# Splitting the second layer's down projection into high and low parts

## What was changed

The units of `dn1` are now split as in the first layer, in four pairs of `w_hi`, `w_lo` buffers, three units ahead of their use; the raw units land in eight slots instead of sixteen. The squared activations of `up1` are stored as high and low parts beside each other, 2 x 136 columns. Each block is multiplied by a matmul of `w_hi` with all 272 columns and one of `w_lo` with the 136 high columns. The two halves of the result are added by VectorE when the output tile is read.

```diff
+U_N = AT["dn1", 0, 0]
+NARROW_RAW, NARROW_PARTS = 8, 4
...
+NARROW = {AT["up1", FF // P - 7 + 2 * m, 0]: U_N + m for m in range(NARROW_PARTS)}
+NARROW |= {U_N + m - NARROW_PARTS + 1: U_N + m for m in range(NARROW_PARTS, NU - U_N)}
...
-            in_turn(("h1", [P, FF // P, OW], F32)),
+            in_turn(("h1", [P, FF // P, 2 * OW], F32R)),
...
+                def narrow_unit(u):
+
+                    kind, j, p = UNITS[u]
+                    key = (kind, j, 0)
+                    wh, wl = w_hi[narrow_part(u)], w_lo[narrow_part(u)]
+                    pe.wait_ge(wlo, split_count(u))
+                    if p == 0:
+                        begin(key)
+                    for k in range(KT):
+                        kt = 8 * p + k
+                        if j == 0:
+                            pe.wait_ge(h_lo_done, FF // P + kt + 1)
+                        ws = slice(k * P, (k + 1) * P)
+                        pe.matmul(bank(BANK[key], 0, 2 * OW), wh[:, ws], h1[:, kt, :], start=kt == 0, stop=False, skip_group_check=True)
+                        ins = pe.matmul(bank(BANK[key], 0, OW), wl[:, ws], h1[:, kt, 0:OW], start=False, stop=kt == FF // P - 1, skip_group_check=True)
+                    if p < 3:
+                        ins.then_inc(part_done, 1)
+                    else:
+                        ins.then_inc(*ps.filled(key))
...
+                def convert_narrow(u):
+
+                    act.wait_ge(*narrow_arrived(u))
+                    act.wait_ge(*narrow_part_left(u))
+                    act.copy(w_hi[narrow_part(u)][:, :], narrow_raw(u)[:, :]).then_inc(whi, 1)
...
-                        act.activation((h_hi if kind == "up0" else h1)[:, j, :], to, ACT.Square).then_inc(h_hi_done, 1)
-                        if kind == "up0":
-                            if j >= 2:
-                                act.wait_ge(h_lo_done, j - 1)
-                            act.activation(relu2[:, j % 2, :], to, ACT.Square).then_inc(squared, 1)
+                        act.activation(h_hi[:, j, :] if kind == "up0" else h1[:, j, 0:OW], to, ACT.Square).then_inc(h_hi_done, 1)
+                        if n >= 2:
+                            act.wait_ge(h_lo_done, n - 1)
+                        act.activation(relu2[:, j % 2, 0:hi - lo], to, ACT.Square).then_inc(squared, 1)
...
+                def convert_narrow(u):
+
+                    dve.wait_ge(whi, split_count(u))
+                    s = narrow_part(u)
+                    dve.tensor_tensor(w_lo[s][:, :], narrow_raw(u)[:, :], w_hi[s][:, :].bitcast(F32), ALU.subtract).then_inc(wlo, 1)
...
+                    if kind == "dn1":
+                        link(ins)
+                        ins = dve.tensor_tensor(y[:, j, 0:W], y[:, j, 0:W], bank(BANK[key], W, 2 * W), ALU.add)
...
+                    if UNITS[u][0] == "up1":
+                        dve.wait_ge(squared, FF // P + f + 1)
+                        dve.wait_ge(h_hi_done, FF // P + f + 1)
+                        dve.tensor_tensor(h1[:, f, OW:2 * OW], relu2[:, f % 2, 0:OW], h1[:, f, 0:OW].bitcast(F32), ALU.subtract).then_inc(h_lo_done, 1)
+                        return
```

More of the change, by code:

```diff
@@ L588, in program @@
         plain_in = [sem(f"plain_in{i}") for i in range(NF)]
+        narrow_in = [sem(f"narrow_in{i}") for i in range(NARROW_RAW)]
         whi, wlo, xhi, xlo, part_done, filled = (sem(n) for n in ("whi", "wlo", "xhi", "xlo", "part_done", "filled"))
@@ L648, in plain_left, with split_count, narrow_at, narrow_raw @@
             return [used_up(U_F - HL0 - HL_EXT + (i - RAW0 - RAW_EXT) // 2)]
+        def split_count(u):
+            return U_F + u - U_N + 1
+        def narrow_at(u):
+            return (u - U_F) % NARROW_RAW
+        def narrow_raw(u):
+            return raw[(raw_slot(U_F) + narrow_at(u)) % (RAW0 + RAW_EXT)]
+        def narrow_raw_left(u):
+            if u - NARROW_RAW >= U_N:
+                return [(wlo, split_count(u - NARROW_RAW)), (whi, split_count(u - NARROW_RAW))]
+            return [used_up(max(v for v in range(U_F, U_N) if (v - U_F) % NF == narrow_at(u)))]
+        def narrow_arrived(u):
+            return narrow_in[narrow_at(u)], 16 * ((u - U_N) // NARROW_RAW + 1)
+        def narrow_part(u):
+            return part_slot(U_F - HL0 - HL_EXT + (u - U_N) % NARROW_PARTS)
+        def narrow_part_left(u):
+            m = u - U_N
+            if m >= NARROW_PARTS:
+                return used_up(u - NARROW_PARTS)
+            at = RAW0 + RAW_EXT + 2 * m
+            return used_up(max(v for v in range(U_F, U_N) if (v - U_F) % NF in (at, at + 1)))
         def plain_arrived(u):
@@ L660, in plain_moving @@
                 return res[:, k, own_cols(1)]
-            if kind == "dn1":
-                return h1[:, k, :]
             return c_mix[:, k, 0:OW]
@@ L813, in load @@
                 def load(u):
+                    if u >= U_N:
+                        for left, n in narrow_raw_left(u):
+                            sp.wait_ge(left, n)
+                        sp.dma_start(narrow_raw(u)[:, :], a["w"][u]).then_inc(narrow_arrived(u)[0], 16)
+                        return
                     if u >= U_F:
@@ L916, in operand_ready @@
                         pe.wait_ge(*ps.free(("c_out", k // 4)))
-                    elif kind == "dn1":
-                        pe.wait_ge(h_hi_done, FF // P + k + 1)
+                def narrow_unit(u):
[16 more added lines that the diff above has]
+                        ins.then_inc(*ps.filled(key))
                 def plain_unit(u):
                     kind, j, p = UNITS[u]
-                    key, down = (kind, j, 0), kind == "dn1"
+                    key = (kind, j, 0)
                     W = MW + 2 if kind in ("ck", "cv") else OW + 2 if kind == "up1" else OW
                     pe.wait_ge(*plain_arrived(u))
-                    if p == 0 or not down:
-                        begin(key)
+                    begin(key)
                     if kind in SHIFTED:
@@ L930, in plain_unit @@
                     for k in range(KT):
-                        kt = 8 * p + k if down else k
                         if (kind, j) in (("ck", 0), ("up1", 0)) and k == KT - 1:
@@ L934, in plain_unit @@
                         if j == 0:
[L935 to L941, removed]
+                            operand_ready(kind, k)
+                        ins = pe.matmul(bank(BANK[key], 0, W), plain(u)[:, k * P:(k + 1) * P], plain_moving(kind, k),
+                                        start=k == 0, stop=k == KT - 1, skip_group_check=True)
+                    ins.then_inc(*ps.filled(key))
                 def gate():
@@ L1314, in _ @@
                         else:
-                            (v_unit if UNITS[s][0] in V_KINDS else plain_unit if s >= U_F else t_unit)(s)
+                            (v_unit if UNITS[s][0] in V_KINDS else narrow_unit if s >= U_N else plain_unit if s >= U_F else t_unit)(s)
                     elif isinstance(s, tuple):
@@ L1676, in _ @@
                                 convert(s)
+                            if s in NARROW:
+                                convert_narrow(NARROW[s])
                             if kind not in ("up1", "cv"):
@@ L2097, in add_residual @@
                     dve.wait_ge(*ps.full(key))
-                    dve.scalar_tensor_tensor(out=y[:, j, 0:W], in0=res[:, j, at:at + W], scalar=ALPHA, in1=bank(BANK[key], 0, W),
-                                             op0=ALU.mult, op1=ALU.add).then_inc(*ps.drained(key))
+                    ins = dve.scalar_tensor_tensor(out=y[:, j, 0:W], in0=res[:, j, at:at + W], scalar=ALPHA, in1=bank(BANK[key], 0, W),
+                                                   op0=ALU.mult, op1=ALU.add)
+                    if kind == "dn1":
+                        link(ins)
+                        ins = dve.tensor_tensor(y[:, j, 0:W], y[:, j, 0:W], bank(BANK[key], W, 2 * W), ALU.add)
+                    ins.then_inc(*ps.drained(key))
                 def hidden_low(u):
                     f = UNITS[u][1]
+                    if UNITS[u][0] == "up1":
+                        dve.wait_ge(squared, FF // P + f + 1)
+                        dve.wait_ge(h_hi_done, FF // P + f + 1)
+                        dve.tensor_tensor(h1[:, f, OW:2 * OW], relu2[:, f % 2, 0:OW], h1[:, f, 0:OW].bitcast(F32), ALU.subtract).then_inc(h_lo_done, 1)
+                        return
                     dve.wait_ge(squared, f + 1)
@@ L2154, in correct @@
                     if kind == "up1" and j >= 2:
+                        dve.wait_ge(squared, FF // P + j - 1)
                         dve.wait_ge(h_hi_done, FF // P + j - 1)
@@ L2313, in _ @@
                             if j == FF // P - 1:
+                                hidden_low(s)
+                        if kind == "up1":
+                            if j >= 2:
+                                hidden_low(s - 2)
+                            if j == FF // P - 1:
+                                hidden_low(s - 1)
```

## The computation

```python
def sq_relu_mlp(x, w_up, w_down):
    return jnp.square(jax.nn.relu(x @ w_up)) @ w_down      # D_MODEL 1024, D_FF 4096

# last step of a layer, ALPHA = (2 * DEPTH) ** 0.25
x = layer_norm(ALPHA * x + sq_relu_mlp(x, w_up[layer], w_down[layer]), g, b)
```

## Baseline

| | |
|---|---|
| time, median of 3 runs | 887.24 us (885.63 to 888.11) |
| profiled execution | 888.35 us, span 886.6 us on the slowest core |
| TensorE busy | 852.9 us (96%), granted clock 0.988 on this core |
| VectorE, ScalarE, GpSimd busy | 483.8 us, 366.4 us, 131.2 us |
| `up1`, second up projection | about 755 to 815.5 us |
| `dn1`, second down projection | 815.5 to 875.1 us, 512 matmul records of 128x136 |
| after it | LayerNorm and stores to 886.6 us; a 136-wide VectorE add there takes 0.30 us |

### Profiler output for the unedited kernel

The page is one execution under the profiler, slowest core; times in us unless marked ns, Lnnn a source line. Parts: engine busy times, 40 slices in busy tenths (PEclk is TensorE's granted clock), DMA queues, the critical chain, the costliest instruction groups (busy, mean ns, idle before and its releaser), DMA issues. The chain is left out here.

```text
span 886.6 us, 17398 instructions; the slowest of 8 cores (879.2 to 886.6 us)
## 1 busy us (share of the span) xinstructions
PE 852.9 (96%) x7182; PEld 818.7 (92%) x7182; DVE 483.8 (55%) x993; ACT 366.4 (41%) x719; POOL 131.2 (15%) x167
## 2 busy tenths in 40 slices
PE   5999999999999999999899999999999989999995
PEld 5999998999999999998679899999999868999995
DVE  4255114766675553346776888885665583333223
ACT  4322224221345862243564588784443253443001
POOL 1100400123331010013301400000122422000012
PEclk9999999999999999999999999999999999999998
DMA  8372325102132132333915556656465943888820
GB/s 265 104 215 108 141 95 149 48 25 72 48 119 72 49 96 75 93 103 104 315 64 190 191 168 177 180 168 211 156 199 155 341 137 127 270 276 281 280 99 26
DMA packets 35071, 132.83 MB, mean 150 GB/s; under 512 B 4452, under 2 KB 5604, under 8 KB 34384
## 3 DMA queue, kind: packets, MB, share of 16 engines
q1 hardware_dynamic: 32528, 119.68, 42.1%
q0 software_dynamic: 2464, 12.04, 4.4%
HBM read 128.75 MB, written 9.77 MB: 156 GB/s over the span
## 5 line engine op out<-in xcount | busy, mean ns | idle before, releaser
L1866 DVE TENSOR_TENSOR w_lo<-w_raw,w_hi 128x1024 fp32r<-128x1024 f32 x123 | 165.1, 1349 | 123.2 <-ACT w_hi L1343 122.1
L1343 ACT CAST w_hi<-w_raw 128x1024 fp32r<-128x1024 f32 x123 | 128.6, 1049 | 157.6 <-PE ps L898 83.9
L979 PE MATMUL ps<-w_hi,x_hi 128*128 128x256 f32 (+1 forms) x416 | 118.5, 285 | 9.8 <-DVE x_lo L2266 9.8
L980 PE MATMUL ps<-w_lo,x_hi 128*128 128x256 f32 (+1 forms) x416 | 118.2, 284 | 0.0
L981 PE MATMUL ps<-w_hi,x_lo 128*128 128x256 f32 (+1 forms) x416 | 118.0, 284 | 0.0
L896 PE MATMUL ps<-x_hi,w_hi 128*128 128x264 f32 (+3 forms) x352 | 109.5, 311 | 0.5 <-DVE w_lo L1866 0.5
L897 PE MATMUL ps<-x_lo,w_hi 128*128 128x264 f32 (+3 forms) x352 | 108.7, 309 | 0.0
L898 PE MATMUL ps<-x_hi,w_lo 128*128 128x264 f32 (+3 forms) x352 | 108.6, 308 | 0.0
L979 PEld LDWEIGHTS ps<-w_hi,x_hi 128*128 128x128 f32 (+1 forms) x416 | 78.6, 189 | 10.2 <-issue 10.1
L981 PEld LDWEIGHTS ps<-w_hi,x_lo 128*128 128x128 f32 (+1 forms) x416 | 78.5, 189 | 0.0
L980 PEld LDWEIGHTS ps<-w_lo,x_hi 128*128 128x128 f32 (+1 forms) x416 | 78.5, 189 | 0.0
(11 more groups left out here) (402 smaller groups left out, 1864.9 us busy)
## 6 DMA issues: line engine op xcount, KB each, us to landing
w_raw<-in_w SPq DMA_DIRECT2D x165, 512.0 KB, 4.1
w_hi_plain<-in_w SPq DMA_DIRECT2D x20, 512.0 KB, 4.9
w_lo_plain<-in_w SPq DMA_DIRECT2D x20, 512.0 KB, 5.0
x_raw<-in_x SPq DMA_DIRECT2D x8, 516.0 KB, 12.3
out_cache<-in_cache SPq DMA_DIRECT2D x8, 512.0 KB, 5.1
kc<-in_kc POOLq DMA_DIRECT2D x1, 2304.0 KB, 11.2
vc<-in_vc POOLq DMA_DIRECT2D x1, 2304.0 KB, 21.7
out_cache<-in_cache SPq DMA_DIRECT2D x3, 672.0 KB, 6.2
```

What stands on the lines that cost most here:

```text
L979: pe.matmul(out, xh, wh[:, k, :], start=kt == 0 and (i == 1 if tiles[0] == "near0" and i < 2 else i % 2 == 0), stop=False, skip_group_chec ...
L980: pe.matmul(out, xh, wl[:, k, :], start=False, stop=False, skip_group_check=True)
L1343: act.copy(w_hi[part_slot(v)][:, :], raw[raw_slot(v)][:, :]).then_inc(whi, 1)
L1866: dve.tensor_tensor(w_lo[s][:, :], raw[raw_slot(v)][:, :], w_hi[s][:, :].bitcast(F32), ALU.subtract).then_inc(wlo, 1)
```

## On the chip

Run time stayed within half a per cent, up by 0.39%.

The changed kernel takes 890.68 us (median of 10 runs, 889.71 to 893.25) against 887.14 us (885.63 to 889.21) for the kernel before: a ratio of 1.0039, 95% interval 1.0028 to 1.0050, or +3.5 us. The interval's lower end lies just inside what the prediction counts as no change (within 0.3%). The profiled execution took 889.69 us.

What follows compares the result with a forecast made beforehand. TensorE was taken as the limit in the second down projection. Pairs (0 to +2.8 us), the final add (about 0.3 us) and perhaps a little at the start summed to +0.3 to +3.5 us: 888.8 us predicted, range 877 to 894.

Steps and rivals of the forecast that it cites:

- the pairs: Second down projection, TensorE: each wide-plus-narrow matmul pair costs 232 to 243 ns against 232, adding 0 to 2.8 us over 256.
- the slope of three load durations: TensorE weight loads of 114, 134 and 189 ns for 40, 64 and 128 columns: 0.85 ns a column beside a fixed 80.
- the narrow matmul's own weights: Second down projection: loading the 136-column matmul's weights, not its 57 ns stream, was taken as its limit, 107 to 118 ns.
- The rival that the narrow matmul runs at a lower column rate: Second down projection: narrow matmul at a quarter of the column rate, 227 ns, pair 352, kernel 918 us; no own chance given.
- conversions should stay off the path: Second down projection: 1.05 us on ScalarE and 1.35 on VectorE a unit fit beside TensorE's 1.9, three units ahead.
- The dependent add: At the kernel's end: one more dependent add lies on the path, about 0.3 us.
- The added low parts of the activations: Up projection: this extra work fits into VectorE's idle time there; no time added.
- little more at the start: At the start: perhaps a small extra cost beside the add at the end; no size given.
- The fast rival: Second down projection: loads hidden under both streams, pair 193 ns, kernel 10 us less, 877 us; faster overall had 0.26.

## Afterwards

### Why the prediction was right in its direction and 1.9 us short

The prediction was 888.8 us, from 877 to 894, with slower as likely as no change (0.37 each) and faster at 0.26. Measured were 890.68 us and a ratio of 1.0039 (1.0028 to 1.0050): slower, and in the range. The measured +3.5 us lies at the upper edge of its sum, +0.3 to +3.5 us, and one of its steps failed. That the total still fell inside is partly luck: the sum allowed the pairs up to 2.8 us, they took 1.3, and the rest of that allowance covered most of 1.9 us that it had put at nothing.

In short: the load of the high weights took back the whole gain of the saved columns (pairs at 236.5 ns instead of about 190), and TensorE's waits for split weights made about half of the loss (1.9 us).

**The main cause, why a quarter fewer columns gave nothing.** A pair of one-pass matmuls (272 and 136 columns) costs 236.5 ns start to start against 231.5 ns for the full-precision matmul that it replaced, +1.3 us over 256. By its columns alone it should be near 190: 170 ns for 408 columns at 2.4 GHz, and some 10 ns a matmul, as the first layer's 264-column matmuls cost 121 ns for 110 ns of columns. What fills the gap is the load of the next block's high weights, which has only the 136-column stream to hide under: with 64 instead of 128 columns of high weights, and every moving column kept, the pair fell to 190 ns; with 64 instead of 136 moving columns in the narrow matmul it stayed at 237, the wide record standing 34 ns longer (370 against 336) instead. The prediction put this term at 0 to +2.8 us from the slope of three load durations, and that held. The Trainium skill, "TensorE: Matmul & The Clock Gate", section "LDWEIGHTS (loading the stationary operand)", gives columns / 1.2 ns for a load, which is 107 ns for 128 columns. The trace agrees in the slope: a load of 128 columns lasted 191 ns and one of 64 columns 138 ns, 0.83 ns a column, with about 85 ns in both records that don't grow with the columns.

**Whose load it is was said wrongly.** The prediction blamed the narrow matmul's own weights. With those halved the pair stayed at 236 ns although each load was 53 ns shorter: they load under the 272-column stream, which hides them. The size came out right because both matmuls load 128 columns.

**The rival that the narrow matmul runs at a lower column rate** (918 us at a quarter of it) fell: with 64 moving columns instead of 136 the pair stayed at 237 ns.

**The failed step: "conversions should stay off the path".** It compared 1.05 us on ScalarE and 1.35 us on VectorE a unit with 1.9 us of TensorE, averages of single operations, and left out VectorE's work at each tile's end (1.9 us) and the order in which the two engines take their work. At each tile's end ScalarE stood 3.8 us at a square that needs VectorE's result, with the next casts behind it, and VectorE then stood 1.32 us for the first cast. That loop takes 7.88 us a tile, TensorE 7.57. With the square moved behind the cast and nothing else, VectorE's wait fell to 0.19 us, the waits for split weights went away, the stage went from 63.1 to 61.2 us and the ratio from 1.0039 to 1.0017: about 2 us, about half of the loss.

**The ends.** The dependent add made the end 0.2 to 0.3 us longer, as predicted (from the last matmul's start to the span's end 11.5 or 11.6 us before, 11.8 or 11.9 us after). The added low parts of the activations did fit into the up projection: from its first matmul to the down projection's first it took 61.0 us against 61.1. So the "little more at the start" didn't come there; one tile later a statistics matmul waited 0.5 us for the first tile, whose end VectorE reaches only behind a split.

The parts: +1.3 (pairs), +1.9 (split weights late), +0.5 (the first tile's statistics), +0.3 (the add) are +4.0 us, against +3.5 us measured, where the interval spans 2.5 to 4.4 us. The 1.9 is the change of the stage with the square moved, the 0.5 the idle time of the weight loads before that matmul.

**The fast rival was priced wrongly too.** Were the loads hidden, the prediction said, the kernel would take 877 us, 10 less. With half of the high weights' columns left out, and so pairs of 190 ns, one run took 887.48 us, and with the square moved as well it was 882.72 us against 887.73 us for the kernel before (0.9948): VectorE's four splits and the tile's end then set 7.03 us a tile, where 32 pairs need 6.1.

### What to carry to other kernels

Cost a stream of matmuls slot by slot: each stream against the load of the weights that come next, not the sum of columns; here a stream shorter than that load (136 columns against 128 columns of weights) saved nothing when it was made shorter still. When work moves to in-order helper engines, add up their whole loop for one tile, with what each waits for from the other, and compare that with the bottleneck engine's time for the tile. Put operations that wait for late results behind those which feed the bottleneck.

### What the runs showed of the hardware

- With the narrow matmul of a pair at 136 or at 64 moving columns, and 128 columns of weights to load for the next matmul, the pair cost the same, 236.5 and 237 ns. The 272-column stream hid the low weights' load whole: 53 ns less of it changed nothing.
- All these loads and matmuls use the full 128 rows of the array. The Trainium skill, "TensorE: Matmul & The Clock Gate", section "Part 3: Packing small matmuls — row/col tiling", under "The mechanism", names two cases in which a weight load is pulled ahead of matmuls in flight, another row group or the background weight buffer, and in its list of what overlaps only the first. Of these only the background buffer can apply to full-row loads, and the trace agrees that they do overlap: by an estimate from that page's load time, 408 columns or 170 ns at 2.4 GHz and two loads of 107 ns would come to 384 ns one after the other, and the pair took 236.5. The narrower rule of the list does not hold here.
- After TensorE had stood for 2.1 us, the profiled core with half of the high weights' columns was granted 0.50 of its clock (1.2 GHz) from 842 to 845 us, and a pair took 340 ns there against 190. The loop of VectorE and ScalarE set the pace then and still took 7.88 us a tile, so the stage lost nothing by it.
- The split of a unit on VectorE took 1222 ns (median) in the second down projection, where the same operation averages 1349 ns in the rest of the kernel, before and after the change alike. What makes the difference wasn't tried.
